# A conformer norm's statistics moved from the second quarter of a branch stage into the first

**Trace summary.** One profiled execution on the slowest core, in us unless ns is written; L12 is line 12 of the kernel. 1 busy time (PEld: TensorE's weight loads), 2 busy tenths in 40 slices (PEclk: granted clock), 3 DMA queues, 4 the chain that ended last, 5 costly groups with the idle time before them and its releaser, 6 DMA issues.

```text
span 956.5 us, 18924 instructions
## 1 busy us (share of the span) xinstructions
PE 931.3 (97%) x7382; PEld 926.5 (97%) x7382; DVE 619.9 (65%) x929; ACT 382.8 (40%) x597; POOL 376.7 (39%) x288
## 2 busy tenths in 40 slices
PE   6999999999999999999999999999999999999995
PEld 6999999999999999999999999999999999999995
DVE  2699999995203888443444699988888788411125
ACT  4323232325536323323232366555455557322223
POOL 4656565666363354354455353000000003434424
PEclk9999999999999999999999999999999999999998
DMA  8533333223222322322334221433433343432202
GB/s 240 158 89 98 88 97 88 77 77 88 67 67 68 99 84 82 99 86 79 99 88 142 68 64 26 133 88 93 125 89 88 103 116 91 146 91 83 77 1 94
DMA packets 166802, 89.35 MB, mean 93 GB/s; under 512 B 4650, under 2 KB 164690, under 8 KB 166753
## 3 DMA queue, kind: packets, MB, share of 16 engines
q1 hardware_dynamic: 164521, 87.75, 32.2%
q10 hardware_dynamic: 2232, 0.92, 0.3%
HBM read 85.49 MB, written 3.17 MB: 93 GB/s over the span
## 4 chain that ended last, share of the span: by engine, by line
PE 87%; DVE 9%; ACT 1%; POOL 1%; issue 1%; DMA 1%; SPq 0%; DVEq 0%; POOLq 0%
PE main L1093 56%; PE main L1326 19%; PE aux L1326 3%; PE main L1242 3%; PE aux L1093 2%; DVE aux L1562 1%; PE main L1443 1%; PE aux L1079 1%; POOL x_lo L623 1%; PE aux L1242 1%; DMA x_tok<-in_x_prompt 1%; DVE merged L1742 1%; DVE main L1739 0%; DVE aux L1774 0%; DVE scr L1646 0%
## 5 line engine op out<-in xcount | busy, mean ns | idle before, releaser
L537 POOL TENSOR_TENSOR w_lo<-raw,w_hi 128x1024 fp32r<-128x1024 f32 (+1 forms) x128 | 282.4, 2210 | 531.4 <-ACT w_hi L660 529.4
L1093 PE MATMUL main<-x_hi,w_lo 128*128 128x272 f32 x1024 | 212.3, 288 | 1.3 <-DVE x_lo L1465 1.2
L1093 PE MATMUL main<-x_hi,w_hi 128*128 128x272 f32 x1024 | 211.9, 288 | 0.0
L1093 PE MATMUL main<-x_lo,w_hi 128*128 128x272 f32 x1024 | 211.1, 288 | 0.0
L660 ACT ACTIVATE w_hi<-raw 128x1024 fp32r<-128x1024 f32 x128 | 135.0, 1058 | 145.5 <-PE main L1093 138.6
L1093 PEld LDWEIGHTS main<-x_hi,w_lo 128*128 128x128 f32 x1024 | 160.8, 188 | 1.8 <-DVE x_lo L1465 1.5
L1093 PEld LDWEIGHTS main<-x_lo,w_hi 128*128 128x128 f32 x1024 | 160.8, 188 | 0.0
L1093 PEld LDWEIGHTS main<-x_hi,w_hi 128*128 128x128 f32 x1024 | 159.9, 189 | 0.0
L1093 PE MATMUL main<-y,w_hi 128*128 128x272 f32 x512 | 84.6, 287 | 0.0
L1562 DVE SCALAR_TENSOR_TENSOR aux<-glu_pad,miscT,aux 128x512 f32<-128x512 f32 x112 | 75.1, 747 | 0.0
L767 ACT ACTIVATE sig<-main 128x544 f32<-128x544 f32 x32 | 20.0, 626 | 131.1 <-PE main L1093 131.1
(11 more groups left out here) (366 smaller groups left out, 2138.0 us busy)
## 6 DMA issues: line engine op xcount, KB each, us to landing
raw<-in_w_in SPq DMA_DIRECT2D x64, 512.0 KB, 4.1
raw<-in_w_ff_gate SPq DMA_DIRECT2D x22, 512.0 KB, 4.0
raw<-in_w_ff_up SPq DMA_DIRECT2D x22, 512.0 KB, 5.0
raw<-in_w_branch SPq DMA_DIRECT2D x32, 256.0 KB, 3.5
raw<-in_w_ff_down SPq DMA_DIRECT2D x16, 512.0 KB, 3.9
raw<-in_w_out SPq DMA_DIRECT2D x8, 512.0 KB, 3.9
raw<-in_w_ff_down SPq DMA_DIRECT2D x8, 384.0 KB, 3.3
x_tok<-in_x_prompt SPq DMA_DIRECT2D x4, 512.0 KB, 6.8
```

The lines of the kernel that those rows point to most:

```text
L537: pool.tensor_tensor(w_lo[s][:, 0:n, :], raw[s][:, 0:n, :], w_hi[s][:, 0:n, :].bitcast(F32), ALU.subtract).then_inc(w_lo_ready, 1)
L1093: mm = pe.matmul(ps[:, h, :], w[s][:, k, :], x[:, h * HALF:(h + 1) * HALF], start=(first and k == 0 and j == 0), stop=(last and k == n - 1 ...
```

**Starting point.**

- median of 3 runs: 958.42 us (957.92 to 959.2)
- the profiled execution: 958.29 us, span 956.5 us
- granted TensorE clock: 0.997 of full speed
- DVE, ACT, POOL busy: 619.9, 382.8, 376.7 us
- DMA: 89.35 MB, mean 93 GB/s

**Reference program.**

```python
z = x @ w_in                        # eight mixer inputs of 512 columns, four gates of 1024
glu    = b_val * sigmoid(b_gate)
b_conv = causal_dwconv(cf_buf, glu, cf_conv_w) + cf_conv_b
y_b    = silu(layer_norm(b_conv, cf_ln_g, cf_ln_b))      # over the 512 channels of a token
# y_a: gated recurrence, y_c: pooled means, y_d: short gated convolution
merged = sum(sigmoid(gate[n]) * (branch[n] @ w_branch[n]) for n in range(4))
x = layer_norm(ALPHA * x + merged @ w_out)
x = layer_norm(ALPHA * x + (silu(x @ w_ff_gate) * (x @ w_ff_up)) @ w_ff_down)
```

**Modification.** The statistics move one quarter forward. POOL's channel sums now stand behind the residues of pass 1's units, before those of pass 2. PE's `b_sums` stands behind the first gate unit of pass 2 of quarter 0; the `side(4)` that stood there moves behind that pair's branch unit, just before `side(5)`, and waits for `bvar_ready`, since it overwrites `aslot(0)`. DVE's `statistics` follows the four subtractions at the end of pass 1 (L1691), ahead of pass 2's products. ACT's square root follows `side(5)`, DVE's reciprocal follows pass 2's two products. `b_sums` has a semaphore of its own, and the three small tiles lie at other addresses.

```diff
 # POOL
-            with pool.Fori(1, 16 // RING) as i:
-                for u in range(RING):
-                    lo(i * RING + (U_MIX + u), u, (8, KW)[u % 2])
+            for u in range(RING):
+                lo(U_MIX + RING + u, u, (8, KW)[u % 2])
             pool.wait_ge(bsq_ready, 1)
             ... # the six channel sums
-            with pool.Fori(16 // RING, (U_OUT - U_MIX) // RING) as i:
+            with pool.Fori(2, (U_OUT - U_MIX) // RING) as i:
 # ACT, pairs()
-                if deviation:
+                if q == 0 and i == 2:
                     act.wait_ge(bvar_ready, 1)
                     act.activation(b_std[:, :], b_std[:, :], ACT.Sqrt).then_inc(bstd_ready, 1)
 # PE, side(j)
+                if j == KW:
+                    pe.wait_ge(bvar_ready, 1)
 # PE, b_sums()
-                    pe.wait_ge(side_out, 3 * KW - 1 + s)
+                    pe.wait_ge(side_out, KW - 1 + s)
 # PE, pairs()
                     unit(u, 2 * mm_, x_in, 0)
-                    if deviation and mm_ == 0:
+                    early = q == 0 and i == 2 and mm_ == 0
+                    if early:
                         b_sums()
-                    if jobs:
+                    elif jobs:
                         side(4 * (i - 1) + 2 * mm_)
                     pe.wait_ge(tile_out[1], t2_)
                     pe.wait_ge(branch_ready, KW)
                     unit(u + 1, 2 * mm_ + 1, xs, 1)
+                    if early:
+                        side(4 * (i - 1) + 2 * mm_)
                     if jobs:
                         side(4 * (i - 1) + 2 * mm_ + 1)
 # DVE
                         ... # the four subtractions of pass 1
-            for q in range(1, 4):
-                if q == 1:
-                    ve.wait_ge(side_done, 3 * KW + 2)
+                    ve.wait_ge(b_summed, 1)
                     statistics(W, b_mean, b_std, b_tmp, bvar_ready)
-                if q == 2:
+                if i == 2:
                     ve.wait_ge(bstd_ready, 1)
                     after(link(ve.reciprocal(b_std[:, :], b_std[:, :])))
+            for q in range(1, 4):
```

More of the change, by code:

```diff
@@ L175, in build @@
         at_sm = at_r + 6 * KW * CH + 3 * KW * CH
-        b_mean, b_std, b_tmp = (at(n, [P, NT], F32, at_sm + j * CH)
-                                for j, n in enumerate(("b_mean", "b_std", "b_tmp")))
+        b_std = at("b_std", [P, NT], F32, at_v)
+        b_mean = at("b_mean", [P, NT], F32, at_u + 4 * CH)
+        b_tmp = at("b_tmp", [P, NT], F32, at_s + 2 * CH)
+        assert CH <= 4 * KW * B * 30
         packed = at("packed", [P, 400], F32, at_u)
@@ L340, in build @@
         pool_own = sem("pool_steps")
-        bsq_summed, th_ready = sem("bsq_summed"), sem("th_ready")
+        bsq_summed, th_ready, b_summed = sem("bsq_summed"), sem("th_ready"), sem("b_summed")
         ya_ready, yb_ready = sem("ya_ready"), sem("yb_ready")
@@ L787, in side, with pairs @@
                                        bias=miscT[:, c, b:b + 1]).then_inc(side_out, 1)
-            def pairs(q, i, tails=False, jobs=False, deviation=False):
+            def pairs(q, i, tails=False, jobs=False):
                 u = i * 4 + (U_MIX + 16 * q)
@@ L833, in _ @@
             act.activation(sq_th[:, :, :], th[:, :, :], ACT.Sqrt, bias=1e-30).then_inc(sqrt_ready, 1)
-            pairs(1, 0, deviation=True)
+            pairs(1, 0)
             for q in range(1, 4):
@@ L1196, in b_sums, with pairs @@
                                        start=True, stop=True)
-                    mm.then_inc(side_done, 1)
-            def pairs(q, i, xs, branch_ready, tails=False, jobs=False, deviation=False):
+                mm.then_inc(b_summed, 1)
+            def pairs(q, i, xs, branch_ready, tails=False, jobs=False):
                 for mm_ in range(2):
@@ L1230, in _ @@
                 if q == 1:
-                    pairs(1, 0, xs, branch_ready, deviation=True)
+                    pairs(1, 0, xs, branch_ready)
                 with pe.Fori(1 if q == 1 else 0, KD // 2) as i:
```

**Forecast.** PE, busy in 97% of the span, was taken as the bound. +1.42 us before side(4) and +1.16 us at quarter 1's head, everything else 0, made +2.58 us: 961.0 us from a median of 958.42, range 958.9 to 962.0.

**After the run.** The kernel needs nearly the same time, 0.27% more.

The changed kernel takes 961.2 us (median of 9 runs, 959.94 to 961.74), the kernel before 958.18 us beside it (9 runs). The ratio is 1.0027, 95% interval 1.0017 to 1.0037: slower, by about what was forecast. It is a small difference, but clear of the noise: the ratio is worth 2.6 us, the two medians differ by 3.0, and the forecast was 2.6. The profiled execution took 960.97 us with a span of 959.2 us, against 958.29 and 956.5; the granted clock is 0.997 in both.

The account below looks back on a forecast made before the run.

Parts of the forecast that it names:

- Moved at no cost: Moved sums, square root, reciprocal and POOL's channel sums were to add nothing; PE's 1.84 us only changes place.
- The softplus rival: Pass 2: POOL's channel sums delay DVE's softplus, PE waits 1 to 2 us, 962.5 us; 0.12, shared with any other hold.
- Step 1: PE's new wait at side(4) in pass 2, POOL's residue holding DVE's mean squared: 1.42 us.
- Step 2: Head of quarter 1: ACT's later gate sigmoid and POOL's residues holding DVE make PE's first product 1.16 us later.
- The bounds: Cost ranges: 0 to 1.9 us at side(4), -0.53 (no hold) to 1.4 us at quarter 1's head.
- Both races: POOL's residues catch DVE's instructions before side(4) and at quarter 1's head; losing both was the forecast, chance 0.58.
- the free pass: Rival: DVE gets the port at once in both places, quarter 1 gains 0.53 us, 957.9 us; chance 0.08.
- What would show it: Signs in both places: L1676 about 2.0 us, PE gaps about 1.3 and 1.7 us, gate sigmoid about 0.7 us late.

Follow-up runs that it names:

- Experiment 3: The changed kernel with POOL's two residues beside the head of quarter 1 cut to 128 columns each; 959.33 us, ratio 1.0010 to the kernel before.
- experiments 1 and 2: The changed kernel, first with the mean squared made from PSUM (959.94 us), second with POOL's first residue of pass 3 waiting for the statistics (959.98 us).
- experiment 7: The kernel before with only ACT's tanh of each chunk moved behind that chunk's sigmoids; 961.56 us, ratio 1.0025.
- experiment 8: The kernel before with mean squared from PSUM, tanh behind each chunk's sigmoids, input gate's product ahead of the reciprocal; 960.00 us, ratio 1.0017.

**Why the prediction was right, point by point.**

- **Moved at no cost.** Right: outside the two steps 0.07 us changed. The root with its two table loads and the reciprocal left no trace. The channel sums on POOL, and softplus beside them:

```profile
236.37 1.35 POOL L605 TENSOR_TENSOR bsq<-bsq 128x544 f32<-128x544 f32 x1 [0.61 <-ACT bsq L822]
244.69 3.63 POOL L539 TENSOR_TENSOR w_lo<-raw,w_hi 128x1024 fp32r<-128x1024 f32 x2
```

```profile
236.22 5.74 DVE L1498 SCALAR_TENSOR_TENSOR spv<-spv 128x4 f32<-128x4 f32 x7
244.67 0.71 DVE L1637 TENSOR_TENSOR merged<-main,sig 128x544 f32<-128x544 f32 x1
```

  The seven steps that took 1.34 us took 5.74, but softplus was over at 244.8, not 248.4, and the product at 245.4, five microseconds before PE wanted it. I had let one DVE step through per POOL instruction; where POOL's next instruction waits for the last, two get through. The softplus rival was priced too high. The count behind it was wrong as well: softplus has 15 instructions, not 12, and nine of them, not eight, were left when the first channel sum began. That this cost nothing follows from the five microseconds of cover, not from the estimate.
- **Step 1**, 1.42 us: measured 1.44. L1682 lasts 2.03 us and ends 0.58 behind the residue, as computed. PE's answer to the clamp took 0.15 us, not 0.06, and the restart 0.08, not 0.11.
- **Step 2**, 1.16 us: measured 1.15, with the wait of 0.75 for the gate and 1.68 for the product (computed: 0.75 and 1.69). Experiment 3 shows that without the residues the head is 1.66 us shorter (15.88 instead of 17.54), close to the 1.16 and 0.53 of the forecast together.
- **The bounds.** Both races were lost, and both costs were in the upper part of their ranges (1.44 of 0 to 1.9, 1.15 of -0.53 to 1.4); the free pass (957.9 us) was the other end. What was argued before the result from L1706 alone, that DVE is held only by its kind of operands, is shown by experiments 1 and 2 and the rows beside them. The lock rule of the Trainium skill (SBUF — State Buffer, on the two separate sides) describes these rows, down to L1680, which reads PSUM and lasts 0.72 us inside the residue. The reciprocal, with its one input in SBUF, lasts 3.55 us whether POOL's residue lies beside it from the start or only at its end (310.26); that is told from the rows alone.
- **What would show it**: all the signs named in the prediction for steps 1 and 2 came (the gap before side(4) is listed as 1.21 us, where about 1.3 was named); L1654 and L1655 lasted 1.43 and 1.81 us where 1.5 and 1.8 were named.

**What to carry to other kernels.**

Before moving a DVE instruction, lay POOL's timeline beside the new place, and look at the kind of its operands: in these traces instructions with two SBUF inputs, or of a fast SBUF-to-SBUF form (0.44 us where the same form from PSUM takes 0.72), waited until POOL's instruction had ended, and those with one input in PSUM did not. Work beside a long instruction that can't be held (here a reciprocal) has a good place without anyone having chosen it, and shortening another engine's chain can move it out of there: time the releaser's new arrival too, not only the freed one. Where an engine loses a stretch of work, its followers start when the next of their inputs comes, here 0.9 us earlier and not 2.7 (L1651 starts 7.91 us behind quarter 1's first gate unit on PE; before, 10.69 us, of which the sums were 1.84).

**What the runs showed of the hardware that was not expected.**

PE's clock fell after a gap inside the kernel. In experiment 7 PE stood still for 2.52 us before the branch unit at 316.69, and that unit took 321.32 - 316.69 = 4.63 us instead of 3.10:

```profile
316.69 0.82 PE L1093 MATMUL main<-y,w_lo 128*128 128x272 f32 x2 [2.52 <-DVE prod L1634]
321.32 0.41 PE L1093 MATMUL main<-x_hi,w_lo 128*128 128x272 f32 x2
```

The table by stretches (PE busy, PEld, DVE, ACT, POOL, granted clock, DMA share, GB/s) shows the lower level, half speed, that is 1.2 instead of 2.4 GHz, and the way back:

```profile
313.00:317.00 4.00, 1.48 (x11) 1.26 (x10) 3.56 (x7) 1.57 (x2) 1.15 (x1) 0.96 0.18 52
317.00:319.00 2.00, 2.00 (x10) 2.00 (x10) 1.83 (x2) 0.00 (x0) 1.20 (x1) 0.50 0.00 0
319.00:321.00 2.00, 2.00 (x14) 2.00 (x14) 1.79 (x5) 0.00 (x0) 0.00 (x0) 0.73 0.54 155
321.00:325.00 4.00, 4.00 (x34) 4.00 (x34) 3.44 (x7) 1.06 (x1) 1.71 (x1) 1.00 0.18 54
```

In experiment 8 the same happened behind a listed wait of 1.8 us: the granted clock was 0.53 in 315 to 317 us and 0.61 in 317 to 319, and the unit took 4.64 us. In the changed kernel the wait of 1.51 us left the clock at 1.00:

```profile
315.00:317.00 2.00, 0.58 (x5) 0.36 (x3) 1.74 (x3) 1.39 (x2) 0.00 (x0) 1.00 1.00 292
317.00:319.00 2.00, 1.91 (x15) 1.91 (x16) 1.68 (x3) 0.18 (x1) 1.74 (x1) 1.00 0.06 18
```

So behind the wait of 1.51 us nothing happened, and behind the two longer ones the clock went down and the branch unit took 1.5 us more in each; in experiment 7 the four stretches add up to about 3.4 us at half speed (0.04 x 4, 0.50 x 2 and 0.27 x 2 us missing, each divided by a half). Whether the length of the gap alone separates these cases was not tried. The list of times speaks against it: in experiment 7 five executions took 961.3 to 962.0 us at a mean granted clock of 0.993 or 0.994, two took 959.0 and 959.1 at 0.996; in experiment 8 ten took 959.7 to 960.8 at 0.994 and one 957.96 at 0.996. These three left no profile, so it is likely but not shown that their clock didn't fall in quarter 1. For a reader of such timelines it means that a gap of PE a little longer than forecast can cost 1.5 us more: that is what the forecasts of experiments 7 and 8 left out. Without it experiment 7 would be slower than the kernel before by the 1.3 us of its head or less (the two executions: by 0.5 and 0.7), and experiment 8 about as fast as the kernel before.
